# Issuing the three bias transfers of a head group behind two or three weight loads instead of one

## The edit

The table that says behind which unit's load a group is issued now names the parts as well. The first group's three parts go behind units 7, 8 and 9, the second's behind 10, 11 and 12, the third's behind 22 (two parts) and 23, the fourth's behind 27 (two parts) and 28. The transfers themselves and what they wait for are unchanged; the wait is now repeated ahead of each part.

```diff
-    BIAS_AFTER = {7: 0, 9: 1, 22: 2, 27: 3}
+    BIAS_AFTER = {7: (0, [0]), 8: (0, [1]), 9: (0, [2]), 10: (1, [0]), 11: (1, [1]), 12: (1, [2]),
+                  22: (2, [0, 1]), 23: (2, [2]), 27: (3, [0, 1]), 28: (3, [2])}
...
-            def load_bias(g):
+            def load_bias(g, blocks):
...
-                for first in range(0, WIN, PART):
+                for first in (PART * i for i in blocks):
...
                 if u in BIAS_AFTER:
-                    load_bias(BIAS_AFTER[u])
+                    load_bias(*BIAS_AFTER[u])
```

## The computation

```python
def sliding_window_attention(h, w_qkv, q_gain, k_gain, sinks, rel_bias, w_o):
    ...
    s = jnp.einsum('bnqkgd,bnskd->bnkgqs', q, kb).astype(jnp.float32) * (HEAD_DIM ** -0.5)
    bias = rel_bias[:, _t5_band_buckets()].astype(jnp.float32)
    bias = bias.reshape(N_KV_HEADS, GQA_GROUP, BLOCK, 2 * BLOCK)
    ...
    s = jnp.where(mask, s + bias, NEG_INF)
    ...
    p = jnp.exp(s - m)
    p = p / (jnp.sum(p, axis=-1, keepdims=True) + jnp.exp(sink - m))
    o = jnp.einsum('bnkgqs,bnskd->bnqkgd', p.astype(vb.dtype), vb)
    return o.reshape(B, S, N_HEADS * HEAD_DIM) @ w_o

def reference(...):
    for i in range(DEPTH):
        h = rmsnorm(x, norm_mix[i])
        mix = sliding_window_attention(...) if i % 2 == 0 else multiscale_pool_mixer(...)
        x = x + mix
        h = rmsnorm(x, norm_ffn[i])
        x = x + conv_gated_mlp(h, ffn_w_up[i], ffn_conv_w[i], ffn_conv_b[i], ffn_w_down[i])
    return x
```

## Baseline

| what | value |
|---|---|
| measured times, 3 runs | 923.31, 995.0, 995.13 us |
| time of the profiled execution | 922.32 us |
| its span | 920.5 us (cores 916.0 to 920.5) |
| TensorE busy | 888.8 us, 97% |
| VectorE, ScalarE, GpSimd busy | 685.4, 589.9, 102.2 us |
| bytes moved, mean rate | 300.73 MB, 327 GB/s |
| ScalarE's weight casts: busy, idle before them, of it until a weight load landed | 430.5, 128.1, 87.7 us |
| 50 to 60 us: TensorE busy, granted clock | 6.58 us, 0.74 |
| 30 to 40 us and 100 to 110 us: rate of the DMA engines | 299 and 287 GB/s |
| first group: transfers issued from, mask addition starts | 31.08, 48.96 us |

### One profiled run, no edit

How to read it: one execution, slowest core, us unless ns; L and a number is a source line. 1 busy time by engine, 2 the same in 40 slices (tenths; PEclk the granted TensorE clock), 3 DMA queues, 4 the chain that set the end, 5 groups by cost and what they waited for, 6 DMA issues and landing times.

```text
span 920.5 us, 10147 instructions; the slowest of 8 cores (916.0 to 920.5 us)
## 1 busy us (share of the span) xinstructions
PE 888.8 (97%) x3722; PEld 525.6 (57%) x3722; DVE 685.4 (74%) x834; ACT 589.9 (64%) x671; POOL 102.2 (11%) x153
## 2 busy tenths in 40 slices
PE   8989999999999999999999998899999999999897
PEld 5655666655565655656655565655555555554445
DVE  2869888777787787787687777558778878666767
ACT  2657777586666666676565767356666766656655
POOL 3362520700000000000000004420000000000000
PEclk9989999999999999999999999799999999999999
DMA  8999999999999999999999999999999999999996
GB/s 249 307 312 326 307 337 334 326 343 334 337 331 330 341 329 339 335 338 331 325 336 338 333 330 342 342 318 341 329 340 327 334 330 337 337 335 334 335 340 198
DMA packets 45352, 300.73 MB, mean 327 GB/s; under 512 B 5171, under 2 KB 8175, under 8 KB 9336
## 3 DMA queue, kind: packets, MB, share of 16 engines
q1 hardware_dynamic: 44904, 299.43, 98.0%
q0 software_dynamic: 400, 0.67, 0.3%
HBM read 299.79 MB, written 0.29 MB: 326 GB/s over the span
## 4 chain that ended last, share of the span: by engine, by line
PE 61%; DMA 30%; DVE 4%; ACT 3%; issue 1%; SPq 1%; POOL 1%; ACTq 0%
DMA raw<-in_w_units 27%; PE ps L967 14%; PE ps L968 14%; PE ps L969 14%; PE ps L957 13%; DMA raw<-in_w_last 3%; DVE w_lo L692 2%; ACT w_hi L487 2%; PE ps L1155 1%; PE ps L980 1%; PE ps L981 1%; PE ps L1084 1%; PE ps L1086 1%; PE ps L1066 1%; PE ps L1208 1%
## 5 line engine op out<-in xcount | busy, mean ns | idle before, releaser
L692 DVE TENSOR_TENSOR w_lo<-raw,w_hi 128x2048 fp32r<-128x2048 f32 x227 | 521.8, 2311 | 124.5 <-ACT w_hi L487 121.8
L487 ACT CAST w_hi<-raw 128x2048 fp32r<-128x2048 f32 x227 | 430.5, 1903 | 128.1 <-DMA raw<-in_w_units 87.7
L967 PE MATMUL ps<-w_hi,h_win 128*84 128x512 f32 (+2 forms) x596 | 249.0, 418 | 7.6 <-DVE w_lo L692 7.6
L968 PE MATMUL ps<-w_lo,h_win 128*84 128x512 f32 (+2 forms) x596 | 236.9, 398 | 0.0
L969 PE MATMUL ps<-w_hi,h_win 128*84 128x512 f32 (+2 forms) x596 | 236.1, 396 | 0.0
L957 PE MATMUL ps<-raw,h_whole 128*84 128x512 f32 (+2 forms) x400 | 179.9, 592 | 0.0
L967 PEld LDWEIGHTS ps<-w_hi,h_win 128*84 128x84 f32 (+2 forms) x596 | 87.3, 147 | 67.8 <-DVE w_lo L692 14.2
L969 PEld LDWEIGHTS ps<-w_hi,h_win 128*84 128x84 f32 (+2 forms) x596 | 87.0, 146 | 52.0 <-issue 1.5
L968 PEld LDWEIGHTS ps<-w_lo,h_win 128*84 128x84 f32 (+2 forms) x596 | 87.1, 146 | 51.7 <-issue 8.1
L957 PEld LDWEIGHTS ps<-raw,h_whole 128*84 128x84 f32 (+2 forms) x400 | 58.0, 146 | 93.0 <-issue 85.1
L967 PE MATMUL ps<-w_hi,g_hl 128*82 128x512 f32 x176 | 72.9, 414 | 1.9 <-DVE w_lo L692 1.8
(11 more groups left out here) (157 smaller groups left out, 664.3 us busy)
## 6 DMA issues: line engine op xcount, KB each, us to landing
raw<-in_w_units SPq DMA_DIRECT2D x260, 1024.0 KB, 9.4
raw<-in_w_last SPq DMA_DIRECT2D x21, 1024.0 KB, 9.4
x_all<-in_x SPq DMA_DIRECT2D x4, 424.0 KB, 12.3
bias<-bias_dram SPq DMA_DIRECT2D x12, 135.6 KB
raw<-in_w_last SPq DMA_DIRECT2D x4, 256.0 KB, 7.4
taps<-in_taps POOLq DMA_DIRECT2D x1, 352.0 KB, 9.0
out<-x_half SPq DMA_DIRECT2D x2, 128.0 KB, 1.8
pool_maps<-in_pool_maps POOLq DMA_DIRECT2D x1, 84.6 KB, 8.0
```

The source lines that it names most:

```text
L487: nc.scalar.copy(w_hi[:, s % HI_SLOTS], raw[u % LO_SLOTS][:]).then_inc(hi_split, 1)
L692: nc.vector.tensor_tensor(w_lo[u % LO_SLOTS][:], raw[u % LO_SLOTS][:], w_hi[:, s % HI_SLOTS].bitcast(F32), ALU.subtract).then_inc(lo_split, 1)
L967: nc.tensor.matmul(o, hi, w_hi[:, hi_at, k, :], start=(first and k == 0), stop=False)
L968: nc.tensor.matmul(o, hi, w_lo[lo_at][:, k, :], start=False, stop=False)
```

## On the chip

Run time went up by 1.1%.

The changed kernel took 934.08 us in the median (932.34 to 1004.75 us in 5 runs), the kernel before 923.31 us (920.95 to 995.13 us in 5 runs). The ratio is 1.0112, with a 95% interval from 1.0082 to 1.0141: by the ratio, about 10 us slower. Runs of a disturbed chip are left out of the ratio; the profiled execution of the changed kernel counts as one by the difference of its two dies, but its 933.09 us is close to the others, so it is read here.

The account below looks back on a forecast made before the run. The prediction took the weight stream, with DMA engines occupied for 98.0% of the span, as the bound. Order alone moves, gains are given back and bias arrives in time, so nought: 923 us, range 919 to 928 us.

Parts of the forecast that it names:

- What bounds the kernel: Whole kernel: the weight stream limits it, its load queue keeping the sixteen DMA engines occupied for 98.0% of the span.
- The last parts arrive in time: Mask additions of the first, third and fourth group: each group's last bias transfer lands 1.3 to 2 us before them.
- A load gains at most 0.9 us per group: Load queue: one or two 135.6 KB transfers of 0.45 us each now stand behind a unit instead of ahead of it.
- The sum is nought, so 923 us: Whole kernel: gains are given back and bias parts arrive in time, so nought, give or take 1 us; 923.3 stays 923.
- The strongest way to slower: Narrow transfers land 3 us later than a load, two mask additions slip, TensorE twice runs dry: about 6 us each, 935 us.

## Looking back

### Why the prediction missed

The main cause of the measured 10 us is a granted clock of 0.81 on TensorE, from about 66 to 226 us, on the cores that end last. On such a core (core 5) the loads waited 68.1 us for TensorE to free weight slots between 120 and 230 us, where in the kernel before they had not waited for it at all, and the DMA engines moved 302 instead of 334 GB/s: 3.5 MB, or 10.5 us of a stream that has no slack, and the core ended 9.0 us later. The four cores of the same execution without that stretch ended at 917.3 to 921.7 us, 0 to 5.7 us after the same cores of the kernel before. With weights of zero, where every core kept a mean clock of at least 0.987, the two versions took 907.82 and 908.92 us: the new order itself costs about 1 us. Whether the new order also brought the low clock on is not shown.

- **What bounds the kernel: right.** The forecast took the load queue, busy for 98.0% of the span, as the limit. It held: with weights of zero TensorE of one core was busy 3.6 us less between 60 and 120 us, and the time moved by 1.1 us. The loss under the low clock also came through the loads, once TensorE freed their slots too slowly.
- **The last parts arrive in time: right.** The last bias part of the first, third and fourth group was forecast to land 1.6, 2.0 and 1.3 us before GpSimd's mask addition, which needs it. The first group's addition ran without a wait, and the other two waited for VectorE's probabilities, not for a transfer. The second group's addition, which the forecast passed over, did wait for its bias, 0.72 us, but ended 27 us before its bias was read.
- **A load gains at most 0.9 us per group: too small.** From the cast of weight unit 6 to that of unit 8, between which two bias parts fewer now stand, it took 7.56 instead of 9.34 us in the mean of the eight cores: 1.8 us gained, twice the forecast, and with weights of zero 1.9 us. So a part of 135.6 KB held the loads up for about 0.9 us, and bytes over the mean rate, 0.45 us, mis-sized it. On core 5 TensorE's wait for the keys shrank from 3.42 to 0.79 us as well. None of this made the kernel faster.
- **The sum is nought, so 923 us: this step failed.** It added up transfers and waits and put the granted clock at no change, without a reason. It had 0.986 to 0.994 on all cores from one profiled execution and took that for the new version too, although two of its three times before were 995 us. In all five timed executions of the changed kernel on that chip at least four cores had a mean clock of 0.964 or less. In the one whose trace was read that was 160 us at 0.81, and core 5 ended 9.0 us later.
- **The strongest way to slower named 935 us.** The measured 934.08 us is near it, but the way was another: it had TensorE run dry twice because the bias came late. The bias was in time, and the clock was low while TensorE was busy. That the two numbers are close is luck.

The Trainium skill, page "TensorE: Matmul & The Clock Gate", section "Seeing it yourself", tells of a peak-current limit that sets a whole die to 13/16 of the clock, and says that operands of zero do not trip it. The trace agrees in the level (13/16 is 0.81), in the four cores of one die that start it together at 66 to 67 us, and in the runs with zeros in the weights, where no such stretch came. Two things differ. By the page the limit holds while the load lasts; here the clock was back at 1.00 from 226 us, with TensorE busy for all of 230 to 240 us. And in the execution of 934.08 us it wasn't a whole die: cores 2 to 5 had mean clocks of 0.961 to 0.964, and cores 0, 1, 6 and 7 0.988 to 0.994. Here the measurement decides.

What stays open is whether the change brings this stretch on. For it speak five of five executions of the changed kernel, each with a core that ended at 930.1 us or later, while three of the five of the kernel before took 920.95 to 923.31 us as a whole. Against it speak two other chips: on one the changed kernel took 942.76 us and the old one 942.22 us, and its cores 4 to 7 kept mean clocks of 0.971 to 0.991 with the change and 0.967 to 0.991 without; on the other, spreading only the first two groups gave 967.36 us, only the last two 967.17 us, and the old kernel 966.72 us. One idea was that the change brings it on by taking away a pause of TensorE near 51 us. It found no support: two cores of the old kernel had no such pause (0.73 and 0.64 us) and kept mean clocks of 0.993 and 0.986; putting the pause back made the changed kernel no faster (944.64 against 942.76 us), and taking it from the old kernel made that no slower (941.57 against 942.22 us). But those chips granted one die a low clock in every version; a chip like the first, on which the old kernel kept its clock on all cores, was not tried again.

### What to carry to other kernels

Ahead of any reading of a 1% difference on all eight cores, set each core's span beside its mean granted clock: if only the cores with the lower clock end later, the instructions that were changed may have cost nothing. Running both versions with weights of zero took that clock out here and left the cost of the order itself. In a kernel whose loads never pause, a slow stretch of TensorE costs only from the point at which a load has to wait for a slot, but what the loads lose then is not made up: from 240 to 550 us they ran at 335 GB/s, against 334 in the kernel before.

### What the runs showed of the hardware

- The same kernel took 923.31, 966.72, 942.22 and 952.51 us in the median on the chips of the four sets of runs. Within a chip the cores with the lower clock end later. On the last one zeros instead of weights brought 952.51 down to 907.82 us and the clock up to 0.987 or more on every core, so the low clock was worth 44.7 us, 4.7%.
- The clock isn't all that differs between chips. In the profiled execution of the kernel before on the first chip, cores with mean clocks of 0.986 to 0.994 ended at 916.0 to 920.5 us; on the third, cores 4 to 7 of the changed kernel with 0.982 to 0.989 ended at 899.9 to 908.4 us. From 240 to 550 us, at a granted clock of 1.00 and a DMA share of 1.00, the first chip's cores moved 333 to 337 GB/s and these four 340 to 341.
- The low clock comes in different shapes: one stretch of 160 us on four cores of a die on the first chip; on the second, with the changed kernel and its pause put back, core 2 at 0.82 from 60 to 80 us, 0.91 from 120 to 230 us and 0.88 from 600 to 900 us, the 0.91 being spells of about 15 us at 0.81 with 1.00 between.
- A VectorE split of 2.29 us took 4.56 us while a GpSimd addition of 2.7 us ran beside it, so where a group's mask addition falls also moves the low parts of the weights.
